# Sixteen prompt attention heads in one chain, with the samples' index scores and top-k between them

**Profiler page.** How to read it: one execution, slowest core, us unless ns; L and a number is a source line. 1 busy time by engine, 2 the same in 40 slices (tenths; PEclk the granted TensorE clock), 3 DMA queues, 4 the chain that set the end, 5 groups by cost and what they waited for, 6 DMA issues and landing times.

```text
span 2559.9 us, 20761 instructions
## 1 busy us (share of the span) xinstructions
PE 2191.7 (86%) x7650; PEld 1242.0 (49%) x7650; DVE 1529.5 (60%) x2686; ACT 462.3 (18%) x879; POOL 363.4 (14%) x363
## 2 busy tenths in 40 slices
PE   6999999887998899998999997777777777777776
PEld 5999999655676443443444443232322222212221
DVE  4433333587457466667544557888888855555554
ACT  4323322322246111012000011111111100100000
POOL 0000000001000111211112222221212122222221
PEclk9999999876998899999999999999999999999999
DMA  5544444322577899999999999999999999999997
GB/s 181 171 140 145 151 145 132 99 68 69 180 301 325 328 425 393 417 424 398 424 425 409 403 422 418 411 417 428 418 428 417 427 428 429 427 424 429 429 424 291
DMA packets 155293, 845.87 MB, mean 330 GB/s; under 512 B 9302, under 2 KB 97170, under 8 KB 108458
## 3 DMA queue, kind: packets, MB, share of 16 engines
q0 software_dynamic: 46080, 671.11, 62.1%
q1 hardware_dynamic: 109114, 173.45, 19.5%
HBM read 834.31 MB, written 10.21 MB: 330 GB/s over the span
## 4 chain that ended last, share of the span: by engine, by line
PE 55%; DMA 28%; DVE 10%; issue 4%; ACT 1%; POOL 0%; SPq 0%; DVEq 0%; POOLq 0%; ACTq 0%
DMA rows_in<-in_peer_uv,expert 27%; PE bank L263 20%; PE bank L294 8%; PE bank L1094 5%; PE bank L1093 5%; PE bank L1095 5%; DVE rows_in L590 3%; PE bank L1270 1%; PE bank L1260 1%; PE bank L279 1%; PE bank L281 1%; PE bank L1078 1%; PE bank L280 1%; DVE diag L565 1%; PE bank L1188 1%
## 5 line engine op out<-in xcount | busy, mean ns | idle before, releaser
L263 PE MATMUL bank<-rows_in,diag 128*128 128x512 f32 (+1 forms) x2560 | 1181.0, 608 | 262.0 <-DVE diag L565 261.7
L590 DVE CUSTOM_DVE_ANT_0 rows_in<-rows_in,x2n 128x2048 f32<-128x2048 f32 x320 | 733.5, 2292 | 518.5 <-DMA rows_in<-in_peer_uv,expert 518.3
L263 PEld LDWEIGHTS bank<-rows_in,diag 128*128 128x128 f32 (+1 forms) x2560 | 448.8, 182 | 976.0 <-issue 541.3
L496 POOL DMA_INDIRECT rows_in<-in_peer_uv,expert x320 | 348.3, 1089 | 1478.3 <-PE bank L263 1310.8
L390 ACT ACTIVATE dots<-dots 128x1 f32<-128x1 f32 x320 | 64.9, 203 | 1501.1 <-DVE dots L590 1501.1
L1093 PE MATMUL bank<-xnh,wh 128*128 128x336 f32 (+2 forms) x928 | 293.0, 316 | 4.7 <-DVE wl L1512 4.7
L1094 PE MATMUL bank<-xnl,wh 128*128 128x336 f32 (+2 forms) x928 | 291.0, 314 | 0.0
L1095 PE MATMUL bank<-xnh,wl 128*128 128x336 f32 (+2 forms) x928 | 290.8, 313 | 0.0
L1512 DVE TENSOR_TENSOR wl<-wring,wh 128x2048 fp32r<-128x2048 f32 (+1 forms) x58 | 132.1, 2279 | 230.0 <-ACT wh L1328 230.0
L1093 PEld LDWEIGHTS bank<-xnh,wh 128*128 128x128 f32 (+1 forms) x928 | 174.3, 188 | 6.7 <-issue 5.4
L1094 PEld LDWEIGHTS bank<-xnl,wh 128*128 128x128 f32 (+1 forms) x928 | 174.4, 188 | 1.3
(11 more groups left out here) (299 smaller groups left out, 1504.3 us busy)
## 6 DMA issues: line engine op xcount, KB each, us to landing
wring<-in_w_in SPq DMA_DIRECT2D x28, 2048.0 KB, 8.3
wf<-in_w_out SPq DMA_DIRECT2D x16, 1024.0 KB, 7.9
wf<-in_peer_wq SPq DMA_DIRECT2D x16, 1024.0 KB, 6.8
wk<-in_w_out SPq DMA_DIRECT2D x32, 512.0 KB, 10.4
wk<-in_peer_wq SPq DMA_DIRECT2D x32, 512.0 KB, 10.3
kT<-in_keys_t SPq DMA_DIRECT2D x16, 512.0 KB, 5.2
vpage<-in_cache_v SPq DMA_DIRECT2D x16, 512.0 KB, 4.5
rows_in<-in_peer_uv,expert POOLq DMA_INDIRECT x320
```

The source lines that it names most:

```text
L263: mm = pe.matmul(accs[t][d][0:w, :], diag[r % ND][:, 0:w], rows_in[r % NG][:, D + 512 * d:D + 512 * d + 512], start=False, stop=(j == ROUN ...
L496: nc.gpsimd.indirect_dma_start(out=rows_in[r % NG][:], out_offset=None, in_=UV_DR, in_offset=bass.IndirectOffsetOnAxis(ap=ids[:, j:j + 1], ...
L590: nc.vector.tensor_tensor_reduce(u, u, x2n[t][:], 1.0, 0.0, ALU.mult, ALU.add, dots[t % 2][:, j:j + 1]).then_inc(S["dot_done"], 1)
```

**Timings so far.**

| what | value |
|---|---|
| time, median of 3 runs (lowest to highest) | 2566.92 us (2566.09 to 2571.26) |
| the profiled execution's own time | 2561.73 us |
| its span | 2559.9 us |
| TensorE (PE) busy | 2191.7 us, 86% |
| VectorE (DVE) busy | 1529.5 us, 60% |
| ScalarE (ACT) busy | 462.3 us, 18% |
| GpSimd (POOL) busy | 363.4 us, 14% |
| first logits of the prompt attention, on TensorE | 593.08 us from the span's start |
| output projection's first product, on the chain | 736.59 us from the span's start |

**Computes.**

```python
def dsa_attend(q, qi, wi, q_pos, k_all, v_all, ki_all, rel_table, topk):
    dots = jax.nn.relu(jnp.einsum('bthd,bsd->bths', qi.astype(F32), ki_all.astype(F32)))
    score = jnp.einsum('bth,bths->bts', wi.astype(F32) * (IDX_D ** -0.5 * IDX_H ** -0.5), dots)
    score = jnp.where(causal[None], score, -jnp.inf)
    _, idx = lax.top_k(score, topk)
    ...
    logits = jnp.einsum('bthd,btjhd->bhtj', q.astype(F32), k_sel) * (A_DH ** -0.5)
    logits = jnp.where(valid[:, None], logits + bias.transpose(0, 3, 1, 2), -jnp.inf)
    p = jax.nn.softmax(logits, axis=-1)
    return jnp.einsum('bhtj,btjhd->bthd', p, v_sel).astype(q.dtype)
```

**Change tried.** The two blocks' heads become one sequence of 16 slots with three more at its end, on all three engines. ScalarE's `mul` takes over the normalising from VectorE, which keeps the reciprocal. The samples' index products go, two a slot, into slots 5 to 8; the score follows in slot 10; of the samples' nine rounds of top-k, two at a time follow the logits of slots 11 to 14 and one those of slot 15. Old loops, which stand above, are left out of the diff.

```diff
@@
 SM = 208
+SLOT_W, SLOT_I, SLOT_S = 4, 5, 10
+def samples_at(k):
+    n = 2 * (k - SLOT_I)
+    return (n, n + 1) if 0 <= n < SB else ()
 def bucket_of(rel):
@@
...
+    for k in range(2 * AH + 3):
+        jobs += [("aL", *divmod(k, AH))] if k < 2 * AH else []
+        jobs += [("wrep",)] if k == SLOT_W else []
+        jobs += [("sI", n) for n in samples_at(k)]
+        jobs += [("aP", *divmod(k - 2, AH))] if 2 <= k < 2 * AH + 2 else []
+        jobs += [("sScore",)] if k == SLOT_S else []
+        jobs += [("aO", *divmod(k - 3, AH))] if k >= 3 else []
     jobs = early + [(key, n % 8) for n, key in enumerate(jobs)]
@@
             "qz_zero", "kwz_done", "natk_sent0", "natk_sent1", "out_sent", "row_sent", "relu_used", "logit_done",
-            "exp_done", "prob_done", "iqz_zero", "iqz_done", "ki_in", "iqz_half", "sO_done", "pz_zero", "knew_done", "wz_done", "keepS_done",
+            "exp_done", "share_done", "prob_done", "iqz_zero", "iqz_done", "ki_in", "iqz_half", "sO_done", "pz_zero", "knew_done", "wz_done", "keepS_done",
             "qpad_zero", "qpad_done", "k_in0", "k_in1", "v_in0", "v_in1", "v_in2", "logitS_done", "expS_done", "probS_done",
@@
...
+            for k in range(2 * AH + 3):
+                i, h = divmod(k, AH)
+                if k < 2 * AH:
+                    t0 = META + P * i
+                    b = open_bank(("aL", i, h))
+                    close(pe.matmul(b[:, 0:TP], projT[:, J_AQ + h, t0:t0 + P], projT[:, J_AK + h, 0:TP], start=True, stop=True))
+                if k == SLOT_W:
                     close(pe.matmul(open_bank(("wrep",))[:, 0:TS], const("spread_h"), iwT[:, TP:T], start=True, stop=True))
...
+                for q in samples_at(k):
+                    b = open_bank(("sI", q))
+                    if q == 0:
+                        pe.wait_ge(S["ki_in"], 16 * 2 * SB)
+                        pe.wait_ge(S["iqz_done"], 1)
+                    close(pe.matmul(b[:, 0:KS], iqz[:, q, :], kiT[:, q, :], start=True, stop=True))
+                if 2 <= k < 2 * AH + 2:
+                    b = open_bank(("aP", *divmod(k - 2, AH)))
+                    pe.wait_ge(S["prob_done"], k - 1)
+                    for j in range(3):
+                        c, w = NAT[j]
+                        mm = flip(b[0:w, j * P:(j + 1) * P], logit[(k - 2) % 3][:, c:c + w], P)
+                    close(mm)
+                if k == SLOT_S:
+                    b = open_bank(("sScore",))
+                    pe.wait_ge(S["wz_done"], 1)
+                    for q in range(SB):
+                        evacuated(pe, ("sI", q))
+                        mm = pe.matmul(b[0:TS, 0:KS], wz[:, q * TS:(q + 1) * TS], reluS[:, q, :], start=(q == 0), stop=(q == SB - 1))
+                    close(mm)
+                if k >= 3:
+                    i, h = divmod(k - 3, AH)
+                    b = open_bank(("aO", i, h))
+                    evacuated(pe, ("aP", i, h))
+                    for j in range(3):
+                        w = NAT[j][1]
+                        mm = pe.matmul(b[:, 0:P], av_nat[0:w, j, DH * h:DH * (h + 1)], probT[(k - 3) % 2][0:w, j, :], start=(j == 0), stop=(j == 2))
+                    close(mm)
             outs = [open_bank(("sO", n)) for n in range(2)]
@@
...
+            for k in range(2 * AH + 3):
+                if k < 2 * AH:
+                    act.wait_ge(S["logit_done"], k + 1)
+                    nc.scalar.activation(logit[k % 3][:], logit[k % 3][:], ACT.Exp, bias=st[:, k % 2:k % 2 + 1],
+                                         accum_out=st[:, 2 + k % 2:3 + k % 2]).then_inc(S["exp_done"], 1)
+                for q in samples_at(k):
+                    b = take(act, ("sI", q))
+                    if q == 0:
+                        for s in range(2):
+                            act.wait_ge(S[f"c_sent{s}"], 32)
+                    give(nc.scalar.activation(reluS[:, q, :], b[:, 0:KS], ACT.Relu), ("sI", q))
+                if 1 <= k < 2 * AH + 1:
+                    n = k - 1
+                    act.wait_ge(S["exp_done"], n + 1)
+                    act.wait_ge(S["share_done"], n + 1)
+                    nc.scalar.mul(logit[n % 3][:], logit[n % 3][:], st[:, 4 + n % 2:5 + n % 2]).then_inc(S["prob_done"], 1)
+                if 2 <= k < 2 * AH + 2:
+                    n = k - 2
+                    key = ("aP", *divmod(n, AH))
+                    b = take(act, key)
+                    nc.scalar.copy(probT[n % 2][:, 0:2, :], b[:, 0:2 * P].rearrange("p (n w) -> p n w", n=2))
+                    give(nc.scalar.copy(probT[n % 2][0:META, 2, :], b[0:META, 2 * P:3 * P]), key)
+                if k >= 3:
+                    i, h = divmod(k - 3, AH)
+                    b = take(act, ("aO", i, h))
+                    give(nc.scalar.copy(mix[i][:, AH + h, :], b[:, 0:P]), ("aO", i, h))
             act.wait_ge(S["pz_zero"], 1)
@@
...
+            def sample_eights(n):
+                link(nc.vector.max(top8S[:], scoreS[:]))
+                left = TOPK_S - 8 * n
+                if left < 8:
+                    link(nc.vector.memset(top8S[:, left:8], GONE))
+                link(nc.vector.match_replace(scoreS[:], top8S[:], scoreS[:], GONE))
+            eights_left = list(range((TOPK_S + 7) // 8))
+            for k in range(2 * AH + 1):
+                if k < 2 * AH:
+                    i, h = divmod(k, AH)
+                    if k >= 3:
+                        take(dve, ("aP", *divmod(k - 3, AH)))
+                    b = take(dve, ("aL", i, h))
+                    give(nc.vector.scalar_tensor_tensor(logit[k % 3][:], b[:, 0:TP], scale_a, bt[:, h, P - P * i:P - P * i + TP], ALU.mult, ALU.add), ("aL", i, h))
+                    evacuated(dve, ("aL", i, h))
+                    link(nc.vector.tensor_tensor(logit[k % 3][:], logit[k % 3][:], keep[i][:], ALU.add))
+                    nc.vector.tensor_reduce(st[:, k % 2:k % 2 + 1], logit[k % 3][:], AX_X, ALU.max, negate=True).then_inc(S["logit_done"], 1)
+                if k:
+                    n = k - 1
+                    dve.wait_ge(S["exp_done"], n + 1)
+                    nc.vector.reciprocal(st[:, 4 + n % 2:5 + n % 2], st[:, 2 + n % 2:3 + n % 2]).then_inc(S["share_done"], 1)
+                if k < AH:
+                    best_eights(1, 1, k == 0, k == AH - 1)
+                if k == SLOT_W:
                     dve.wait_ge(S["iqz_zero"], 1)
                     b = take(dve, ("wrep",))
                     give(nc.vector.tensor_tensor(n_block(wz), b[:, 0:TS].rearrange("p (b t) -> p b t", t=ST),
                                                  const("same_t").rearrange("p (b t) -> p b t", t=ST), ALU.mult), ("wrep",))
                     evacuated(dve, ("wrep",))
                     dve.sem_inc(S["wz_done"], 1)
...
+                if k == SLOT_S:
+                    b = take(dve, ("sScore",))
+                    give(nc.vector.tensor_tensor(scoreS[:], b[0:TS, 0:KS], const("causal_s"), ALU.add), ("sScore",))
+                    evacuated(dve, ("sScore",))
+                if k > SLOT_S:
+                    for n in eights_left[:2]:
+                        sample_eights(n)
+                    eights_left = eights_left[2:]
             link(nc.vector.tensor_scalar(keepS[:], scoreS[:], -2.0e38, NEG, ALU.is_gt, ALU.mult))
```

More of the change, by code:

```diff
@@ L1210, in _ @@
             close(flip(b[0:SB * MH, P:2 * P], nsa[:], P))
-            for i in range(2):
-                t0 = META + P * i
-                if i:
-                    close(pe.matmul(open_bank(("wrep",))[:, 0:TS], const("spread_h"), iwT[:, TP:T], start=True, stop=True))
[L1216 to L1248, removed]
@@ L1396, in _ @@
                     index_relu(*divmod(SB * h + q, IH))
[L1397 to L1417, removed]
```

**Effect.** The edit hardly moved the run time (+0.25%).

The kernel became slower: 2571.61 us against 2566.64 (medians of 20 runs each), a ratio of 1.0025 with a 95% interval of 1.0013 to 1.0037, so 3.3 to 9.5 us. A ratio here is not the quotient of the two medians, which differs from it by up to about 0.001.

What follows compares the result with a forecast made beforehand. The prediction took TensorE's slots, one stalled VectorE instruction and the samples' top-k as the chain. Its steps put the third sample's logits at 670 us against 674.42, taken as 4 us saved: 2563 us, 2556 to 2569 in 8 of 10 cases.

Steps and rivals of the forecast that it cites:

- The stall on VectorE goes: Normalising at 599.55 us, which took 5.37 us where its like take 0.36, should not stall on ScalarE.
- The stall's gain turns into a wait for index keys: At slot 5, TensorE would arrive by about 608 us and wait for index keys landing at 616.
- VectorE sets 3.5 us a slot: After slots 7 to 10, VectorE's three operations, reciprocal and two top-k rounds set the pace: four slots of 3.5 us.
- The heads' drain ends near 658 us: After four VectorE-paced slots, the last logits and their drain end near 658 us, with the samples' mask ready.
- If the clock falls, 2 us are lost: If the clock falls in the VectorE-bound slots, 2 of the 4 to 5 us saved are lost.
- The forecast's rival: Key wait keeps the clock low in slots 5 to 10, half-filled slots into samples: some 8 us lost; slower overall 0.12.
- The third sample's keys cost 1 us: At the third sample's logits, its keys move the start from about 669 to 670 us.

**Why the prediction was wrong.**

The prediction was 4 us faster, 2563 us with a range of 2556 to 2569; the kernel became some 5 us slower, 2571.6.

**The main cause.** Moving the samples' index products into slot 5 put them ahead of the landing of their keys. TensorE works in program order, so it stood idle for 6.0 us and ran the next two slots at the lower clock. With the keys' load alone brought forward by 9.1 us (the page numbers read earlier), the stretch from first logits to output projection fell from 150.0 to 140.1 us, where it was 143.5 before the change, and the kernel's ratio to the one before from 1.0025 to 0.9985. The second cause is the rounds of top-k between the logits, worth 5.6 us of stretch when they alone went back behind the heads (144.4 us), and 3.4 on top of the early page numbers (136.7). The forecast had the wait for keys in its sum; what it missed came behind the samples' score.

**The stall on VectorE goes.** Right, and all of it is gained. One normalising took 5.37 us beside GpSimd's fills of zeros, the other fifteen 0.36; on ScalarE all took about 0.51. That part alone, put into the kernel before, gave a stretch of 138.1 us and a ratio of 0.9979. The Trainium skill's page "SBUF — State Buffer", in "SBUF: two separate sides", says that GpSimd shares one pair of ports with VectorE as an exclusive lock, which only some VectorE instructions take, and that ScalarE never waits on anyone; the trace agrees, in that the instruction ended at 604.92 us, just behind the fill shown here, which ended at 604.76, and in that two normalisings on ScalarE took 0.51 us beside the same fill.

```profile
600.83 3.93 POOL L1465 MEMSET qpad<- 128x4608 f32 x1
```

**The stall's gain turns into a wait for index keys.** Right in place: a wait from about 608 to 616 us was forecast, and on the scale of the kernel before, whose first logits start at 593.08 us, the first index product came at 615.9. Of the 8 us, 6.0 were waited. The forecast end of the score, about 639 us, is where it fell on that scale (638.7: 45.6 us behind the first logits).

**VectorE sets 3.5 us a slot.** Right: logits came every 3.3 us.

**The heads' drain ends near 658 us.** This is the step that failed. It ended at 663.1 on the same scale, 70.0 us behind the first logits. The mask was ready in time, 11 us before it was read, but TensorE had waited 0.89 and 1.16 us for probabilities in slots 12 and 13, which VectorE paced, and its clock fell to 0.50 in slot 13. From the last row maxima to the first sample's logits it took 7.9 us; with each head's logits formed three times over in slots 11 to 15 the clock held and it took 5.0. The other 2.2 of the 5.1 us late were mis-sized at either clock: behind the four slots paced by VectorE the forecast left 5 us for the last logits and the drain together.

**If the clock falls, 2 us are lost.** The mechanism was named and its size was the mis-sized term: 2.9 us in the drain, 1.6 in the first sample's logits (5.36 against 3.77) and 2.6 in the third's (6.33 against 3.77, the clock having fallen again in a wait), 7.1 in all. The kernel before paid this once too, behind its wait for the mask:

```profile
665.84 0.66 PE L1262 MATMUL bank<-keepS,c 64*64 64x264 f32 x2 [3.12 <-DVE keepS L1753]
666.42 5.46 PE L1260 MATMUL bank<-kT,qpad 128*64 128x264 f32 x16
```

After the change the second sample's logits took 3.77 us in place of 5.46, so behind the score the lower clock cost 5.4 us net. The forecast's rival, a clock low through slots 5 to 10 and half-filled slots that keep it low into the samples, came to 2571 us. Its second half happened; its first did not, as the clock rose in slot 7. That its time is right is in part luck. The Trainium skill's page "TensorE: Matmul & The Clock Gate", in "Loop structure matters more than you think", says that the loop nest decides whether matmuls keep the fast clock; the traces agree, with 0.50 in the drain of the changed kernel and 1.00 there with the logits formed three times over.

**The third sample's keys cost 1 us.** They cost 2.9, the second term mis-sized. The keys are loaded once the first sample's logits are done, and stood behind six pages of values; with the keys sent ahead of four of these, the wait was 0.36 us. Before the change TensorE did not wait for them.

Sum: the third sample's logits were forecast at 670 us and began at 678.2 on the scale of the kernel before, 8.2 late, and took 2.6 longer. That is 10.8 of the 10.9 us between the 4.4 forecast as gain and the 6.5 lost.

**What the change had to win was small.** Nine rounds of top-k lasted 9.8 us on the chain before, but TensorE waited only 3.1 us for the mask, because the first sample's products ran under them. And the wait for the third sample's keys came in its place: from the first sample's logits to the third's it took 15.4 us before and 15.1 after, with the load of these keys issued in both once the first sample's logits were done; with these keys sent ahead of four pages of values it took 12.6. In the changed kernel with the rounds put back behind the heads, the mask was never waited for. With the page numbers read early and the rounds behind the heads, the rest of the change, the one chain without a drain between the blocks among it, is worth 1.4 us beside ScalarE's normalising alone (136.7 against 138.1). That is less than the chance of 2.8 us told below, and the timed ratios, 0.9975 and 0.9979, do not tell the two apart.

What stays open: the clock rose 26 or 32 us after the first logits in executions whose program was the same up to there, worth 2.8 us, so the sizes taken from one profiled execution are that uncertain. Of the 9.9 us, the 6.2 of the wait itself are free of this. By the timed ratios the two larger effects are 10.3 and 8.5 us (1.0025 less 0.9985 and 0.9992, times 2566.6 us), with intervals of several microseconds.

**What to carry to other kernels.**

Before moving work forward in an in-order queue, look up when its data lands, not only when the engine has room; a product placed ahead of its load blocks all behind it. Spreading one engine's work between another's steps gains only what the other truly waited for, and the slots it stretches can cost the other its clock, which is paid in the stage that follows. Where a change has several parts, try each alone: here one part was nearly the whole gain.

**What the runs showed of the hardware.**

Adding work made a stretch faster: ten repeated products kept the clock at 1.00, and from the score to the output projection the kernel took 105.6 us in place of 108.1. Behind a wait of 2.9 us for keys the next sixteen products took 6.33 us in place of 3.77. A wait of 1.81 us in the drain left the clock at 1.00 where the products had been repeated; behind one of 1.51 us, without the repeats and with the rounds of top-k behind the heads, the first sample's logits took 5.46 us. And reading sixteen page numbers held the load queue up by some 9 us: read ahead of the last mLSTM head, they let the first key load issue 4.0 us behind the first logits, and not 13.1.
